# A thirteenth half expert converted to bf16 in DRAM during the expert selection

## The edit

One more entry of `PRE`, unit 30. Its copy from DRAM to DRAM is issued behind the loads of units 0, 1 and 2 and ahead of the gathers of expert 0, and counts on a semaphore of its own, which is waited for ahead of the load of unit 30. That load reads bf16.

```diff
         def pool_pre(e, j):
             u = PRE[j]
+            if PRE_AT[j][0] == "k":
+                e.dma_start(out=pre_gu[j], in_=wgu_d[u], max_dma_last_dim=RUN).then_inc(S["late_done"], 32)
+                e.dma_start(out=pre_dn[j], in_=wdn_d[u], max_dma_last_dim=RUN).then_inc(S["late_done"], 16)
+                return
...
             load_dn(e, 2)
+            pool_copies(e, ("k", 0))
             pool_rows_in(e, 0)
             pool_rows_in(e, 1)
-            e.wait_ge(S["pre_done"], 48 * len(PRE))
+            e.wait_ge(S["pre_done"], 48 * (len(PRE) - 1))
             for e_ in range(E):
                 for half in range(2):
                     u = 2 * e_ + half + 3
+                    if u == PRE[-1]:
+                        e.wait_ge(S["late_done"], 48)
...
-PRE = [3, 5, 8, 10, 13, 15, 18, 20, 22, 24, 26, 28]
+PRE = [3, 5, 8, 10, 13, 15, 18, 20, 22, 24, 26, 28, 30]
-PRE_AT = [("x", 0), ("p", 3), ("p", 7), ("p", 8), ("z", 0)] + [("d", t) for t in (1, 3, 5, 7, 9, 11, 13)]
+PRE_AT = [("x", 0), ("p", 3), ("p", 7), ("p", 8), ("z", 0)] + [("d", t) for t in (1, 3, 5, 7, 9, 11, 13)] + [("k", 0)]
```

More of the change, by code:

```diff
@@ L86 @@
 AGAIN = {"tk_pt": "du_ug0", "tk_tr": "du_ug1", "tk_c": "du_ak0", "tk_n": "du_ak1",
-         "tk_st": "du_r10", "tk_sc": "du_r11", "tk_pv": "do_st0"}
+         "tk_st": "du_r10", "tk_sc": "du_r11", "tk_pv": "do_st0", "late_done": "ds_by0"}
 def build_nc():
```

## The program it belongs to

```python
h = h + _hybrid_mixer(_rmsnorm(h, ...), ...)
h = h + _expert_choice_ffn(_rmsnorm(h, ...), router_w, w_gate, w_up, w_down)

def _expert_choice_ffn(xn, router_w, w_gate, w_up, w_down):
    cap = EC_CAPACITY * T // N_EXPERTS              # 256
    probs = softmax(xn @ router_w)
    gate, idx = lax.top_k(swapaxes(probs, 1, 2), cap)
    xg = xn[bidx, idx]
    h = silu(xg @ w_gate) * (xg @ w_up)
    y = (h @ w_down) * gate[..., None]
    return zeros_like(xn).at[bidx, idx].add(y)
```

## Baseline

| | |
|---|---|
| time, median of 3 runs | 2183.18 us (2179.72 to 2183.27) |
| profiled execution: its own time | 2189.93 us |
| its span, slowest core (core 4) | 2188.3 us |
| spans of the 8 cores | 2153.4 to 2188.3 us |
| PE busy | 1594.2 us (73%) |
| DVE, ACT, POOL busy | 861.8, 644.1, 429.3 us |
| q0, the queue of GpSimd's DMAs | 310.55 MB, 86.4% of the 16 DMA engines' span |
| last load of units 0 to 2 issued | 1026.45 us |
| first gate/up matmul of expert 0 | 1097.32 us |
| first matmul of the last expert's first unit (30) | 2070.24 us |

### One profiled run, no edit

One profiled execution on the slowest core, in us unless ns is written; L12 is line 12 of the kernel. 1 busy time (PEld: TensorE's weight loads), 2 busy tenths in 40 slices (PEclk: granted clock), 3 DMA queues, 4 the chain that ended last, 5 costly groups with the idle time before them and its releaser, 6 DMA issues.

```text
span 2188.3 us, 40876 instructions; the slowest of 8 cores (2153.4 to 2188.3 us)
## 1 busy us (share of the span) xinstructions
PE 1594.2 (73%) x15369; PEld 1132.0 (52%) x15369; DVE 861.8 (39%) x1837; ACT 644.1 (29%) x1289; POOL 429.3 (20%) x408
## 2 busy tenths in 40 slices
PE   1777886999998886777199687748766767777662
PEld 1323434777786775445176555536544555555441
DVE  2699663656665776335522111111211111111015
ACT  4568642444444443233021111111101111111014
POOL 1154004334333442111011011101101101111000
PEclk9867786778988998777599888879878888888885
DMA  8989998389999797995849999999999999999988
GB/s 204 120 101 119 111 111 96 46 96 105 104 108 108 88 99 98 221 246 136 146 149 206 186 217 204 201 192 202 225 177 220 227 226 223 206 205 215 174 164 316
DMA packets 91929, 361.14 MB, mean 165 GB/s; under 512 B 6288, under 2 KB 13328, under 8 KB 82576
## 3 DMA queue, kind: packets, MB, share of 16 engines
q0 software_dynamic: 74656, 310.55, 86.4%
q1 hardware_dynamic: 17136, 48.81, 6.5%
HBM read 530.43 MB, written 113.25 MB: 294 GB/s over the span
## 4 chain that ended last, share of the span: by engine, by line
PE 32%; another core or an unknown queue 13%; DMA 7%; DVE 3%; issue 2%; ACT 2%; POOL 0%; SPq 0%; DVEq 0%; ACTq 0%; POOLq 0%
PE ps L806 18%; PE ps L786 10%; DMA h_rows<-arena,idx 4%; DMA h_rows<-arena 2%; PE ps L711 2%; PE ps L720 1%; DMA arena<-h_rows 1%; PE ps L773 1%; DVE selb L1392 1%; PE ps L764 1%; ACT arena L1101 0%; PE ps L730 0%; DVE arena L1489 0%; DVE sel L1392 0%
## 5 line engine op out<-in xcount | busy, mean ns | idle before, releaser
L806 PE MATMUL ps<-arena 128*128 128x256 bf16 x4096 | 546.3, 293 | 249.6 <-DVE arena L1458 163.0
L806 PEld LDWEIGHTS ps<-arena 128*128 128x128 bf16 x4096 | 424.1, 105 | 372.6 <-issue 268.9
L1458 DVE TENSOR_TENSOR arena<-arena,ps 128x256 bf16<-128x256 f32 x256 | 107.5, 420 | 643.7 <-ACT arena L1084 643.7
L786 PE MATMUL ps<-arena 128*128 128x512 bf16 x1024 | 273.4, 396 | 34.5 <-DMA arena<-wdn 31.1
L1084 ACT ACTIVATE arena<-ps 128x256 f32<-128x256 f32 x256 | 96.4, 383 | 607.5 <-PE ps L806 607.5
L375 PE MATMUL ps<-arena 128*128 128x512 bf16 x512 | 155.4, 471 | 45.6 <-ACT arena L860 27.1
L786 PEld LDWEIGHTS ps<-arena 128*128 128x128 bf16 x1024 | 103.7, 102 | 120.6 <-issue 51.2
L649 PE MATMUL ps<-arena 64*64 64x128 f32 (+1 forms) x2560 | 153.1, 261 | 15.6 <-issue 6.7
L649 PEld LDWEIGHTS ps<-arena 64*64 64x64 f32 x2560 | 126.5, 140 | 32.7 <-issue 28.9
L1164 DVE SCALAR_TENSOR_TENSOR arena<-arena,cw 128x2048 f32<-128x2048 f32 x48 | 135.9, 2832 | 10.4 <-ACT arena L862 5.8
L375 PEld LDWEIGHTS ps<-arena 128*128 128x128 bf16 x512 | 57.9, 115 | 135.7 <-issue 133.0
(11 more groups left out here) (245 smaller groups left out, 2301.8 us busy)
## 6 DMA issues: line engine op xcount, KB each, us to landing
arena<-wgu POOLq DMA_DIRECT2D x20, 4096.0 KB, 71.8
pre_gu<-wgu POOLq DMA_DIRECT2D x12, 4096.0 KB, 43.2
arena<-pre_gu POOLq DMA_DIRECT2D x12, 4096.0 KB, 68.1
arena<-wdn POOLq DMA_DIRECT2D x20, 2048.0 KB, 70.9
pre_dn<-wdn POOLq DMA_DIRECT2D x12, 2048.0 KB, 60.3
arena<-pre_dn POOLq DMA_DIRECT2D x12, 2048.0 KB, 71.3
arena<-x SPq DMA_DIRECT2D x32, 512.0 KB, 10.9
h_rows<-arena SPq DMA_DIRECT2D x16, 512.0 KB, 12.4
```

The source lines that it names most:

```text
L786: op = e.matmul(pf(jc * 2 + half), HTT[:, fc, jc * 128:(jc + 1) * 128], WDN[u % 3][:, fc % 8, half * 512:(half + 1) * 512], start=(fc == 0 ...
L806: op = e.matmul(pf(hb)[:, gu * 256:(gu + 1) * 256], WGU[u % 3][:, gu, dc, (fc % 8) * 128:(fc % 8 + 1) * 128], XG[e_ % 2][:, dc, :], start= ...
L1458: e.tensor_tensor(out=HTT[:, fc, :], in0=SGs[fc % 2][:, :], in1=pf(4 + fc % 2)[:, 256:512], op=ALU.mult).then_inc(S["e_ht"], 1)
```

## Timing with the edit

Change in run time: +1.4%.

| | before | after |
|---|---|---|
| median, us | 2182.0 (2179.72 to 2183.27, 4 runs) | 2213.05 (2207.81 to 2216.21, 4 runs) |
| ratio to before | | 1.0143, 95% interval 1.0129 to 1.0157 |
| spans of the 8 cores, us | 2153.4 to 2188.3 | 2174.1 to 2211.8 |
| q0, MB | 310.55 | 316.84 |

The change made the kernel 31 us slower. The profiled execution of the kernel before had cores 4 to 7 at a lower granted clock (0.83 against 0.85), as happens on one die in some executions of every kernel here, so ratios leave out the executions that it makes clearly slower, and some readings are given for cores 0 to 3 alone.

A forecast was written before the change was run, and what follows sets the result against it. The prediction took the DMA engines to bound the kernel once the experts run. From 2183 us, 50 of delay less 18 saved summed to 2215; it forecast 2214 us, between 2199 and 2226.

The forecast's parts named there:

- The DMA engines bound the expert stage: Expert stage: DMA share 1.02 from 1700 to 1800 us; unit 30's bf16 load takes 19 to 21 us, not 38, saving about 18.
- A copy from DRAM to DRAM takes about 60 us for a unit: End of the selection: the copy, begun at 1082 us, ends at about 1142, while the hole is only 37 us long.
- The queue is served in order: Expert 0's gathers, issued at 1087.71 us behind the copy, cannot pass it; rows come at about 1142 us instead of 1092.
- The whole expert stage shifts rigidly by about 50 us: Expert stage: TensorE starts about 50 us later, and unit 3's load, waiting for unit 0's matmuls, moves from 1119 to 1169.
- The sum: Whole kernel: 2183 us before, plus 50 for the later start, less 18 for unit 30's shorter load, gives 2215 us.
- The way to a faster kernel that the prediction named: Start of expert stage: gathers served beside a copy at 167 GB/s ending at 1120 us, for 2166 us; faster given 0.07.

## Review

### Why the prediction was right

The cause of the measured loss is that the copy stood ahead of expert 0's gathers in the one queue that GpSimd's DMAs use. Their rows landed only with the copy's end, TensorE's first gate/up matmul came 55.2 us after the first gather instead of 9.8 (mean of the cores), and the load of unit 3, which waits for those matmuls, came as much later. That cost 45.4 us. The gain from the faster load of unit 30 paid back 13.7.

- **The DMA engines bound the expert stage, so a shorter load near its end shortens the kernel.** Right. With unit 30 read as bf16 and no copy made, the kernel took 2148.46 us against 2167.72. The prediction had 18 us for it. The expert stage, from the first gate/up matmul to the final gather, took 999 us there, about 18 less than the estimate for the kernel before (1017), and with the whole change it was 13.7 us shorter than before, in a comparison where the kernel before took 2182 us. Why the two differ is open.
- **A copy from DRAM to DRAM takes about 60 us for a unit (6.3 MB as bf16), too long for the 37 us in which the DMA engines were idle.** Right, a little high: with nothing else served it took some 56 us. On most cores a float32 load wrote about 167 GB/s to the chip's buffers and read twice that, 334 GB/s of DRAM traffic; the copy wrote 109 and read twice that, 327 GB/s. The traffic rate is nearly the same, and the copy has half as much again to move. Cores 2 and 3 are an exception: in the changed kernel their float32 loads wrote only 130 to 138 GB/s from 1040 to 1060 us. The Trainium skill, "DMA: Bandwidth & Descriptors", section "Specifications", puts one core's share of the memory at about 358 GB/s; these rates lie a little under it. It was no ceiling for a core in every stretch, though: in the changed kernel core 3 loaded unit 3, which is bf16, at 401 to 437 GB/s from 1122 to 1137 us, while core 2 moved nothing. Slices of 1.5 us from 1100 us, core 3:

```profile
GB/s 0 0 0 0 11 0 0 0 0 0 0 0 0 0 153 410 437 431 421 431 431 426 421 404 401 197 8 0 0 46 134 161 177 161 150 145 142 191 164 161
```

- **The queue is served in order, so no gather passes the copy.** Right. With the copy moved behind the gathers, the first matmul was on time and the loss fell from 1.43% to 0.38%. With unit 30's float32 weights copied unconverted from SyncE's queue in 4 KB packets, the gathers passed a full set of DMA engines and TensorE started 20.7 us after the first gather (9.8 before). With packets of 57 KB there it started after 67.5 us, as the engines take turns between queues packet by packet. The Trainium skill, same page, section "Queues, rings and completion order", states that each engine goes round its queues at the granularity of a packet; the trace agrees, 129 packets of one queue beside 133 of the other in 50 us.
- **The whole expert stage shifts rigidly by about 50 us.** The mechanism is right, the term was a little too large: the start moved by 45.4 us in the mean of the cores. With the copy alone and unit 30 still loaded from float32, the kernel was 2.29% slower in one comparison and 2.72% in another. In the first of these the expert stage kept its length, 1017.8 us against about 1017; in the other it did so on four of the eight cores and was about 10 us longer in the mean of the rest.
- **The sum.** 50 us of cost less 18 of gain made plus 32 us, 2215, and the forecast was 2214; measured were plus 31 and 2213.05. Part of this is luck: the cost was 5 us too high and the gain, in the changed kernel, 4 too high. The parts are means of the cores and the time is that of the slowest, which moved 4 us more than the mean (27.3).
- **The way to a faster kernel that the prediction named: a copy at the 167 GB/s of the loads, which ends inside the hole, with the gathers served beside it.** It did not come about on either count: the copy wrote 109 GB/s and took 56 us against a hole of 37, and nothing passed it within its queue. Even with the gathers put ahead the kernel was 8 us slower than before, because unit 3's load then waited 31 us behind the copy.

### What to carry to other kernels

An idle stretch of the DMA engines is free only for work that is done before the next transfer on the critical path is issued, and a small gather behind a big copy in the same queue waits for all that is left of it. Even the down block alone, a third of the bytes, made the first matmul 7.5 us later. Before filling a hole, compare the copy's length with the time from the end of the last load to that transfer, here about 56 us against some 6, and not with the length of the hole, 37; if the chain that ends the hole starts with that transfer, the hole just moves. Converting float32 to bf16 in DRAM costs three units of traffic (two read, one written) to save one later, so it pays only where the engines would otherwise be idle for most of the copy: here it took 56 us to save 14 to 18.

### What the runs showed of the hardware that was not expected

Another queue is no way past a full set of DMA engines by itself. With a copy issued by SyncE and its packets at 57 KB on average, one turn of its queue and GpSimd's took about 6 us, and the gathers of expert 0 needed some ten turns, so that TensorE waited 63.2 us for their rows (1.2 before). With the same copy in 4 KB packets this wait was 12.4 us. What the gathers gained, later transfers paid in part: the loads of unit 3 and up then shared the engines with the rest of the copy, and the expert stage grew by 33 us, an estimate from 1050 us against about 1017.
